# Conditioning rows taken only at FFN chunks, and weight conversions that begin two blocks later

## The edit

Rows are taken at the 22 chunks of a block alone; before, there were 30 places in a block, the 8 down groups of the first half among them. Block 0 keeps its 16 rows, block 1 its 32; the other 64 were taken one at each place from block 2 on, and are now spread evenly over the 88 chunks of blocks 3 to 6. The conversions, before spread over 130 chunks from the start of block 1, are spread over 86 chunks from the start of block 3. The order of rows and of conversions, and what each does, are the same.

```diff
-HOOKS = 30
-        def hook(fc):
-            return fc if fc < 12 else fc + 8
-
         def ada_at(i, t):
             if i == 0:
                 return range(32 + 16 * min(t, 11) // 11, 32 + 16 * min(t + 1, 11) // 11)
             if i == 1:
-                return range(48 + 32 * t // HOOKS, 48 + 32 * (t + 1) // HOOKS)
-            k = 80 + HOOKS * (i - 2) + t
-            return range(k, k + 1) if k < 144 else range(0)
+                return range(48 + 32 * t // NFC, 48 + 32 * (t + 1) // NFC)
+            t += NFC * (i - 3)
+            return range(80 + 64 * max(0, t) // 88, min(144, 80 + 64 * max(0, t + 1) // 88))
 
         def later(i, t, n):
-            return (i + (t + n) // HOOKS, (t + n) % HOOKS)
+            return (i + (t + n) // NFC, (t + n) % NFC)
...
-                        if (i, hook(fc)) in HALF_AT:
-                            mod_half(HALF_AT[(i, hook(fc))])
+                        if (i, fc) in HALF_AT:
+                            mod_half(HALF_AT[(i, fc)])
...
-                        if h == 0 and (i, 12 + dc) in HALF_AT:
-                            mod_half(HALF_AT[(i, 12 + dc)])
...
-                    load_rows(i, hook(fc))
-                    if fc == 11:
-                        for t in range(12, 20):
-                            load_rows(i, t)
+                    load_rows(i, fc)
...
-                        ada_hook(i, hook(fc))
+                        ada_hook(i, fc)
...
-                        if h == 0:
-                            ada_hook(i, 12 + dc)
...
-                t = NFC + 130 * c // len(todo)
+                t = 3 * NFC + 86 * c // len(todo)
                 gp.wait_ge(pe_done, G.end[("u1", t // NFC, t % NFC)])
                 conv(name, out_ap, in_ap)
```

More of the change, by code:

```diff
@@ L282, in build_program @@
         for i_ in range(NB):
-            for t_ in range(HOOKS):
+            for t_ in range(NFC):
                 for k_ in ada_at(i_, t_):
```

## The computation

```python
mod = jax.nn.silu(c) @ ada_w + ada_b
(sh1, sc1, g1, sh2, sc2, g2, sh3, sc3, g3) = jnp.split(mod, N_MOD, axis=-1)
h = modulate(rmsnorm(x, norm1_g), sh1, sc1)
x = x + 0.5 * g1[:, None, :] * swiglu(h, ffn1_w_gate, ffn1_w_up, ffn1_w_down)
h = modulate(rmsnorm(x, norm2_g), sh2, sc2)
x = x + g2[:, None, :] * hybrid_mixer(h, w_in, forget_bias, conv_w, group_norm_g, w_out)
h = modulate(rmsnorm(x, norm3_g), sh3, sc3)
x = x + 0.5 * g3[:, None, :] * swiglu(h, ffn2_w_gate, ffn2_w_up, ffn2_w_down)
return rmsnorm(x, final_g)
```

## Baseline

| | |
|---|---|
| median of 3 runs | 3218.18 us |
| profiled execution | 3230.28 us |
| its span, slowest core (all: 3196.4 to 3228.7) | 3228.7 us |
| TensorE busy | 2910.3 us, 90% |
| VectorE, ScalarE busy | 1124.8 us, 1524.9 us |
| chain that ended last, share by engine | PE 80%, DMA 7%, ACT 6%, DVE 2% |
| of it, loads of the late conditioning rows | 3% |
| of it, stores of normalized rows (hms<-hst) | 1% |

### Profiler output for the unedited kernel

The page is one execution under the profiler, slowest core; times in us unless marked ns, Lnnn a source line. Parts: engine busy times, 40 slices in busy tenths (PEclk is TensorE's granted clock), DMA queues, the critical chain, the costliest instruction groups (busy, mean ns, idle before and its releaser), DMA issues.

```text
span 3228.7 us, 42840 instructions; the slowest of 8 cores (3196.4 to 3228.7 us)
## 1 busy us (share of the span) xinstructions
PE 2910.3 (90%) x13572; PEld 1254.0 (39%) x13840; DVE 1124.8 (35%) x1832; ACT 1524.9 (47%) x2529; POOL 67.5 (2%) x146
## 2 busy tenths in 40 slices
PE   0798988999999979899998999999999999989997
PEld 0343433444444434344333334334334333423343
DVE  1433443533323344334334334224323322521243
ACT  0220323224224354445544555674775677498631
POOL 1000000000000000000000000000000000000000
PEclk9899989999999989999998999999999999999998
DMA  9949786665463344235335235225324422612253
GB/s 205 216 111 204 150 191 149 162 170 113 100 162 84 108 144 131 92 118 177 104 110 171 85 99 189 77 87 190 93 84 126 142 79 63 195 61 68 75 174 111
DMA packets 124534, 417.22 MB, mean 129 GB/s; under 512 B 14688, under 2 KB 20832, under 8 KB 118752
## 3 DMA queue, kind: packets, MB, share of 16 engines
q1 hardware_dynamic: 97344, 306.43, 31.8%
q0 software_dynamic: 13152, 82.86, 13.1%
q10 hardware_dynamic: 13824, 25.17, 2.7%
HBM read 410.75 MB, written 72.37 MB: 150 GB/s over the span
## 4 chain that ended last, share of the span: by engine, by line
PE 80%; DMA 7%; ACT 6%; issue 4%; DVE 2%; ACTq 0%; SPq 0%; DVEq 0%; POOL 0%; POOLq 0%
PE pb L444 18%; PE pb L347 16%; PE pb L456 9%; PE pb L365 9%; PE pb L512 7%; PE pb L490 5%; PE pb L427 5%; PE pb L558 3%; PE pb L404 3%; DMA ada_late<-ada 3%; DMA ada_early<-ada 2%; ACT pt L803 2%; PE pb L392 2%; PE pb L334 2%; DMA hms<-hst 1%
## 5 line engine op out<-in xcount | busy, mean ns | idle before, releaser
L803 ACT ACTIVATE pt<-pb,biasT 128x512 bf16<-128x512 f32 (+3 forms) x1152 | 682.2, 649 | 290.5 <-PE pb L490 188.6
L444 PE MATMUL pb<-hF,wsl 128*128 128x512 bf16 x2737 | 758.9, 389 | 57.3 <-DVE sg L1074 46.3
L444 PEld LDWEIGHTS pb<-hF,wsl 128*128 128x128 bf16 x2816 | 249.4, 99 | 375.6 <-issue 167.9
L512 PE MATMUL pb<-pt,Vc 128*128 128x512 bf16 (+3 forms) x1135 | 336.6, 371 | 33.1 <-ACT pt L803 21.0
L669 ACT ACTIVATE sl<-pb 128x512 bf16<-128x512 f32 x176 | 104.6, 594 | 542.0 <-PE pb L347 519.0
L456 PE MATMUL pb<-actT,wsl 128*128 128x512 bf16 x1371 | 345.5, 380 | 2.2 <-issue 0.8
L347 PE MATMUL pb<-hT,W1g 128*128 128x512 bf16 x1378 | 336.9, 384 | 7.5 <-ACT hT L637 5.8
L1074 DVE SCALAR_TENSOR_TENSOR sg<-th,pb 128x512 bf16<-128x512 f32 x176 | 121.0, 688 | 613.1 <-ACT th L772 555.8
L347 PE MATMUL pb<-hT,W1u 128*128 128x512 bf16 x1381 | 332.8, 381 | 1.8 <-issue 0.2
L365 PE MATMUL pb<-actT,wd 128*128 128x512 bf16 x1381 | 311.5, 383 | 17.9 <-DVE actT L954 16.3
L954 DVE TENSOR_TENSOR actT<-pb,sl 128x512 bf16<-128x512 f32 x176 | 121.6, 691 | 430.6 <-PE pb L347 334.5
(11 more groups left out here) (126 smaller groups left out, 2118.8 us busy)
## 6 DMA issues: line engine op xcount, KB each, us to landing
wsl<-sin SPq DMA_DIRECT2D x88, 512.0 KB, 4.9
wsl<-s2g SPq DMA_DIRECT2D x88, 512.0 KB, 3.7
wsl<-s2u SPq DMA_DIRECT2D x88, 512.0 KB, 3.6
ada_late<-ada ACTq DMA_DIRECT2D x96, 256.0 KB, 7.5
wsl<-s2d SPq DMA_DIRECT2D x64, 384.0 KB, 3.0
wd<-s1d SPq DMA_DIRECT2D x56, 384.0 KB, 21.8
wsl<-s2d SPq DMA_DIRECT2D x64, 320.0 KB, 2.9
wd<-s1d SPq DMA_DIRECT2D x56, 320.0 KB, 6.0
```

The costliest lines, as they stand in the source:

```text
L444: mm = e.matmul(ps[:], wv[:, kc, (fc % 2) * 128:(fc % 2 + 1) * 128], hF[:, kc, :], start=(kc == 0), stop=(kc == 7))
L512: mm = e.matmul(po[:, n0:TB], Vc[:, kb, pr, c0:c0 + 128], pt[(2 * s + half) % 6][:, n0:TB], start=(kb == 0), stop=(kb == nkb - 1))
L803: e.activation(pt[(2 * s + half) % 6][:, n0:TB], ps[:, n0:TB], AF.Exp, bias=biasT[:, kb, h:h + 1], scale=0.125).then_inc(a_p, 1)
```

## Timing with the edit

Run time went up by 1.8%.

The changed kernel took 3261.14, 3272.50 and 3292.10 us in three runs; against the kernel before on the same chip the ratio is 1.0182 (95% interval 1.0100 to 1.0263), and in a second measurement on another chip it was 1.0250 (1.0121 to 1.0379). The change makes the kernel slower. In some executions of any of these kernels one die is slower at a lower clock; times and ratios leave these executions out, and where a profiled execution was one of them its trace is read on a core of the other die.

What follows compares the result with a forecast made beforehand. TensorE was taken to bound the FFN blocks; 33 us off blocks 1 and 2, against 32 us lost in blocks 3 to 6 for an old 28, gave near 28 us saved: 3190 us, range 3165 to 3216.

Steps and rivals of the forecast that it cites:

- The gain in blocks 1 and 2: First FFN, blocks 1 and 2: block 2 near 118 us and block 1 near 124, so 33 us come off.
- TensorE's waits on sums of conditioning rows: FFN blocks, 230 to 1122 us: TensorE's waits on VectorE for these sums, 31.2 us, named among those opening the gaps.
- The DMA share of blocks 3 to 6: Blocks 4 to 6, now with rows and conversions: DMA shares estimated at 0.65 to 0.75, against 0.71 in old block 3.
- the term of 8 us lost in each of blocks 3 to 6: Blocks 3 to 6, rows beside conversions: some 8 us lost in each of the four, 32 us in all.
- an old 28: Blocks 3 and 5 of the kernel before: 28 us lost, set against the 32 us expected after.
- the stores without slack: FFN blocks: stores of normalized rows have no slack; one landed late in the old chain, 18.15 us.
- the strongest other side: Blocks 3 to 6: denser conversions delay the stores, 20 us each, giving about 3235 us; chance of slower 0.09.
- The rows' slack: Blocks 3 to 6: conditioning rows have more slack there, while stores of normalized rows have none; no separate size.

## Review

### Why the prediction was wrong

The prediction was 3190 us, some 28 us faster; the runs took 3261 to 3292 us, a ratio of 1.0182 (1.0100 to 1.0263).

**The main cause.** The change packs the same 54 conversions into 86 chunks instead of 130, one per 1.6 chunks instead of 2.4, in blocks that also load conditioning rows. Conversions, rows and SyncE's transfers share 16 DMA engines, and SyncE's queue is the one that loses: in the first 41 us of blocks 3 to 6 it moved 2.81 to 3.88 MB, where it had moved 4.44 to 5.64 MB before. So the down weights land late (medians of 33.5 to 54.8 us in these blocks, 19.8 to 27.2 before), and the stores of normalized rows that SyncE issues behind them later still (33.24 us in the chain of block 3). ScalarE has three buffers for those rows, waits for the oldest store, and holds up the activations that TensorE's down groups need: TensorE waited 89.0 us there, against 16.3 before. With the conversions alone put back the ratio to the kernel before was 0.9957 (0.9908 to 1.0005); with the conversions alone moved it was 1.0077 (1.0027 to 1.0127); with eight buffers in place of three, and all transfers as the change has them, 0.9992 (0.9947 to 1.0037). The first two show that without the dense conversions there is no loss and that they slow the kernel by themselves, the third that the loss reaches TensorE for the most part by ScalarE's wait.

**What the rows add.** Blocks 1 to 7 took 892 us before, 883 with the rows alone moved, 919 with the conversions alone moved and 931 with both. The rows' move is a small gain at the old pace and a further loss of some 12 us beside dense conversions. These are single executions, and the pace also decides which weight units fall into which block; no run separates the two.

**What was right.** The gain in blocks 1 and 2 was forecast at 33 us, to 124 and 118 us; it was 39 us, to 118 each. TensorE's waits on sums of conditioning rows, 31.2 us before, are gone. The DMA share of blocks 3 to 6 was estimated at 0.65 to 0.75 and was 0.61 to 0.74.

**The step that failed.** It is the term of 8 us lost in each of blocks 3 to 6, 32 us in all against an old 28. Counted as that 28 is, above the 118 us of a block without a gap, these blocks lost 33, 32, 22 and 18 us, 105 in all. The prediction named the stores without slack and gave the case of 20 us in each block, with about 3235 us, as the strongest other side, at a chance of 0.09 for a slower kernel; that was the case that came, and two blocks went far over even its price. The mechanism was seen and its size was not. No working stood behind the 8; beside it stood only the mean share of the DMA engines over a block, 0.65 to 0.75 expected against 0.71 in the old block 3, which had itself lost 22 us. That share could not give the price. It was 0.73 in the new block 3, hardly more than the old 0.71, and even over the first 41 us of blocks 3 to 6 it was no higher after the change (0.77 to 0.79) than before (0.73 to 0.87). What changed was how those 41 us of the engines were divided: on average over the four blocks the conversions took 31% before and 37% after, the rows 4 and 8%, and SyncE's queue, which has the deadline, 46 and 32%.

**The rows' slack.** The prediction gave the rows more slack in blocks 3 to 6. They did stop holding TensorE directly, but with eight buffers each of these blocks had a late row in the chain, 39.12 us in block 4. With the rows moved and the conversions in their old place the time is that of the kernel before, within 1%.

**How the engines are shared.** In block 3, which starts at 465 us, the queues of the conversions, of SyncE and of the rows moved 105, 104 and 101 packets in 5 us, with 55.4% of the engines' time spent on the conversions. The Trainium skill says, on the page "DMA: Bandwidth & Descriptors", section "Queues, rings and completion order", that each engine goes round the queues that have work, a packet at a time, and that within one queue descriptors are consumed in the order of the ring. The trace agrees with both: the counts are nearly equal, and no packet of the store's size moved until 526 us, when the weights issued before it were through. Turns of equal count are not turns of equal time: worked out from the shares, a conversion's packet held an engine for some 0.42 us there and one of SyncE's for 0.23 us. In the next block 121 conversion packets took 43.3% of the engines' time in 41 us, some 2.3 us each, and there the down weights were latest. That another queue for the stores would have cured it was not tried.

### What to carry to other kernels

When background transfers are moved out of some stages, work out the pace they get in the stages that remain, within the part of the stage where they are released, and look there for the transfer with the fewest buffers behind the longest queue. The engines' mean share does not show it; the bytes that the queue with the deadline moves before the deadline do (here 4.44 to 5.64 MB before and 2.81 to 3.88 MB after, at nearly the same share). A freed stage is worth its idle time once; a stage in which that queue falls behind pays with a stall in each of its repetitions. Here five more buffers of 1 KB per partition brought a ratio of 1.0182 back to 0.9992.

### What the runs showed of the hardware

The granted TensorE clock fell with the gaps and came back late. This is busy time of the changed kernel around the gap in block 3 (stretch and its length in us, busy us of TensorE, its weight loads, VectorE, ScalarE and GpSimd, granted clock, DMA share, GB/s). The clock is 1.00 before the gap and 0.63 on average in it, with TensorE busy for 1.91 of 24 us. It is 0.50, the lower of the two levels (1.2 GHz), for the next 12 us, in which TensorE is busy for 4.59, then 0.94 over 10 us of nearly unbroken work, and 1.00 again from 560 us.

```profile
500.00:514.00 14.00, 13.89 (x64) 6.36 (x65) 4.78 (x7) 3.04 (x5) 1.03 (x2) 1.00 0.99 169
514.00:538.00 24.00, 1.91 (x9) 0.69 (x7) 0.52 (x1) 1.21 (x2) 0.52 (x1) 0.63 0.85 143
538.00:550.00 12.00, 4.59 (x11) 1.50 (x12) 6.27 (x10) 3.74 (x6) 0.00 (x0) 0.50 0.48 150
550.00:560.00 10.00, 9.95 (x44) 4.39 (x44) 2.57 (x4) 0.00 (x0) 0.00 (x0) 0.94 0.90 297
560.00:574.00 14.00, 13.95 (x70) 6.85 (x69) 3.90 (x7) 1.11 (x2) 0.52 (x1) 1.00 0.45 108
```

The long blocks have 120.9 to 121.7 us of TensorE busy time where the blocks without a gap have 117.42, so the 15 to 30 us of idle time in such a block come with about 4 us more in slower matmuls and in the few row sums that these blocks have besides.
